# Delta rule: the order of two masked copies of a chunk's inverse, and a second semaphore between them

## What was changed

VectorE copies the turned half first and signals `x_ready` with it; the plain half follows and signals a new semaphore, `y_ready`. TensorE waits for `x_ready` ahead of `z_part`, as before, and from the third level on also for `y_ready` ahead of `p_part`.

```diff
@@ -1863,10 +1863,11 @@
                 w, n = j % 2, 2 * (LEVELS - 1) * j + 2 * (lv - 1) + u + 1
                 dve.wait_ge(S["p_ready"], n)
                 dve.sem_inc(S["seen"], 1)
-                if lv < LEVELS - 1:
-                    dve.copy_predicated(xx[w][u][:, 0, :, :], all_heads(mask[:, 0, lv, :]), by_head(ps[u][:, 1, :]))
                 dve.copy_predicated(xx[w][u][:, 1, :, :], all_heads(mask[:, 1, lv, :]),
                                     by_head(ps[u][:, 2, :])).then_inc(S["x_ready"], 1)
+                if lv < LEVELS - 1:
+                    dve.copy_predicated(xx[w][u][:, 0, :, :], all_heads(mask[:, 0, lv, :]),
+                                        by_head(ps[u][:, 1, :])).then_inc(S["y_ready"], 1)
 
             def new_state(j, u):
                 c, w = 2 * j + u, j % 2
@@ -2062,6 +2063,8 @@
                 pe.wait_ge(S["z_copied"], 2 * (LEVELS - 1) * j + 2 * (lv - 1) + u + 1)
                 if lv == 1 and c >= 2:
                     pe.wait_ge(S["o_step"], 2 * (c - 1))
+                if lv >= 2:
+                    pe.wait_ge(S["y_ready"], 2 * (LEVELS - 2) * j + 2 * (lv - 2) + u + 1)
                 for h in range(G_HEADS):
                     if lv < LEVELS - 1:
                         pe.matmul(blk(ps[u][:, 1, :], h), z[u][:, h, :], xx[w][u][:, 0, h, :], start=True, stop=True)
```

More of the change, by code:

```diff
@@ L1631, in delta_rule @@
                  "lowb_ready", "kT_turned", "qT_turned", "kT_copied", "qT_copied", "gram_ready", "attn_ready",
-                 "nega_ready", "attnT_ready", "x_made", "lv0_ready", "x0_ready", "x_ready", "z_ready", "z_copied",
+                 "nega_ready", "attnT_ready", "x_made", "lv0_ready", "x0_ready", "x_ready", "y_ready", "z_ready", "z_copied",
                  "p_ready", "w_ready", "w_copied", "vn_ready", "vn_copied", "o_ready", "state_ready", "o_step",
```

## The program it belongs to

```python
def _gdn_chunked(q, k, v, g, beta):
    ...
    decay = jnp.where(tril, jnp.exp(jnp.where(tril, diff, 0.0)), 0.0)
    a_mat = jnp.where(strict, jnp.einsum('bhncd,bhnsd->bhncs', kb, kc) * decay, 0.0)
    u = lax.linalg.triangular_solve(a_mat, vb, left_side=True, lower=True, unit_diagonal=True)
    w = lax.linalg.triangular_solve(a_mat, kb * jnp.exp(gcum)[..., None], left_side=True, lower=True, unit_diagonal=True)
    ...
    def step(S, xs):
        q_d, k_d, u_i, w_i, a_i, dec = xs
        v_new = u_i - jnp.einsum('bhcd,bhde->bhce', w_i, S)
        o = jnp.einsum('bhcd,bhde->bhce', q_d, S) + jnp.einsum('bhcs,bhse->bhce', a_i, v_new)
        S = S * dec[..., None, None] + jnp.einsum('bhcd,bhce->bhde', k_d, v_new)
        return S, o
```

## Baseline

| what | value |
|---|---|
| time, median of 3 runs | 3401.65 us (3400.82 to 3401.86) |
| the profiled execution: time, span | 3399.18 us, 3397.4 us |
| PE busy over the span | 2793.5 us (82%) |
| DVE busy over the span | 1900.4 us (56%) |
| ACT busy over the span | 1251.4 us (37%) |
| the pairs' stretch, 1386 to 1957 us: PE, DVE, ACT busy | 443.10, 316.14, 124.87 us of 571 |
| granted TensorE clock: that stretch, and 1631 to 1636 us in it | 0.95, 0.85 |

### One profiled run, no edit

One profiled execution on the slowest core, in us unless ns is written; L12 is line 12 of the kernel. 1 busy time (PEld: TensorE's weight loads), 2 busy tenths in 40 slices (PEclk: granted clock), 3 DMA queues, 4 the chain that ended last, 5 costly groups with the idle time before them and its releaser, 6 DMA issues. The chain is left out here.

```text
span 3397.4 us, 40584 instructions
## 1 busy us (share of the span) xinstructions
PE 2793.5 (82%) x15295; PEld 1864.8 (55%) x15295; DVE 1900.4 (56%) x3315; ACT 1251.4 (37%) x2102; POOL 422.7 (12%) x518
## 2 busy tenths in 40 slices
PE   6997999999998897777777848777787777877778
PEld 3443445654445555677777825455555554655555
DVE  3330111234555332656555448889887978979742
ACT  0000011221110001222222227676777675786763
POOL 0001000000003200223223321111000000000000
PEclk9998999999999898889999967888889888988889
DMA  3104222321121312111111066554334233321223
GB/s 98 58 34 115 94 93 87 106 75 56 56 82 43 103 38 76 38 32 32 32 32 32 26 145 171 154 130 124 101 92 106 56 84 91 85 55 56 84 66 109
DMA packets 259781, 267.14 MB, mean 79 GB/s; under 512 B 41071, under 2 KB 200495, under 8 KB 252418
## 3 DMA queue, kind: packets, MB, share of 16 engines
q1 hardware_dynamic: 247210, 238.87, 24.9%
q0 software_dynamic: 3840, 18.94, 1.8%
q10 hardware_dynamic: 8544, 6.83, 0.6%
HBM read 200.70 MB, written 63.98 MB: 78 GB/s over the span
## 5 line engine op out<-in xcount | busy, mean ns | idle before, releaser
L954 PE MATMUL ps_f<-hT,w_blk 128*128 128x512 f32 x1792 | 860.4, 615 | 19.9 <-DMA w_blk<-in_w_in 19.9
L954 PEld LDWEIGHTS ps_f<-hT,w_blk 128*128 128x128 f32 x1792 | 317.6, 193 | 302.5 <-issue 276.4
L2394 PE MATMUL ps_a<-kidxT,qi_tile 128*128 128x512 f32 (+3 forms) x1216 | 349.7, 429 | 133.7 <-DVE row_max L2689 77.9
L2505 ACT ACTIVATE relu<-ps_a 128x1024 f32<-128x1024 f32 (+5 forms) x352 | 276.5, 812 | 343.2 <-PE ps_a L2394 213.6
L2394 PEld LDWEIGHTS ps_a<-kidxT,qi_tile 128*128 128x128 f32 x1216 | 247.6, 220 | 216.3 <-DVE row_max L2689 96.4
L2612 DVE SCALAR_TENSOR_TENSOR score<-relu,val,score 128x1024 f32<-128x1024 f32 (+5 forms) x330 | 330.9, 1033 | 41.2 <-ACT relu L2505 33.1
L2417 PE MATMUL ps_a<-ident,logit 128*128 128x128 f32 x1088 | 167.4, 299 | 121.1 <-ACT relu L2505 56.5
L2408 PE MATMUL ps_a<-keyT,q_tile 128*128 128x512 f32 (+3 forms) x640 | 207.9, 455 | 59.5 <-ACT probT L2534 33.1
L2618 DVE TENSOR_SCALAR_CACHE_REDUCE hit_dve<-score,mids 128x384 bf16<-128x384 f32 (+6 forms) x182 | 255.2, 1402 | 0.3
L2514 ACT ACTIVATE hit_act<-score,mids 128x512 bf16<-128x512 f32 (+6 forms) x182 | 247.0, 1357 | 18.5 <-DVE half_delta L2663 17.5
L2689 DVE CUSTOM_DVE_ANT_0 logit<-ps_a,mask_bias 128x1024 f32<-128x1024 f32 (+7 forms) x192 | 170.9, 910 | 142.1 <-PE ps_a L2408 135.9
(11 more groups left out here) (445 smaller groups left out, 4237.5 us busy)
## 6 DMA issues: line engine op xcount, KB each, us to landing
w_out_blk<-in_w_out SPq DMA_DIRECT2D x272, 128.0 KB, 2.8
w_out_blk<-in_w_out SPq DMA_DIRECT2D x136, 256.0 KB, 3.0
featT<-out_stage SPq DMA_DIRECT2D x28, 1024.0 KB, 4.8
qi_tile<-featT SPq DMA_DIRECT2D x56, 256.0 KB, 4.8
qi_tile<-feat_low SPq DMA_DIRECT2D x56, 256.0 KB, 5.8
w_blk<-in_w_in SPq DMA_DIRECT2D x24, 512.0 KB, 5.3
feat_low<-raw SPq DMA_DIRECT2D x12, 1024.0 KB, 7.1
qkv_in<-featT SPq DMA_DIRECT2D x16, 768.0 KB, 7.8
```

The costliest lines, as they stand in the source:

```text
L954: last = pe.matmul(ps[:, n, :], w_blk[:, u, b, :], hT[:, b, cols(n)], start=(b == 0), stop=(b == KB - 1))
L2394: last = pe.matmul(ps[:, c - c0:e - c0], qi[:, part, h, :], keep["kidxT"][:, c:e], start=part == 0, stop=part == 1)
L2505: act.activation(relu[k % 2][:, 0:c1 - c0], ps_a[place["i", t, h, n] % 3][:, 0:c1 - c0], ACT.Relu).then_inc(S["relu_done"], 1)
```

## Timing with the edit

Run time went down by 0.84%.

The kernel takes 3378.16 us (median of 4 runs, 3372.49 to 3378.43) against 3401.32 us before (4 runs): 0.9916 of the time, 95% interval 0.9900 to 0.9931, so 23.2 us less. The two profiled executions have spans of 3376.3 and 3397.4 us, 21.1 us apart.

The account below looks back on a forecast made before the run. TensorE's waits for the second chunk's turned half were taken to bound the delta-rule stage: 3401.65 - 24.8 = about 3377 us, with 2 us from the clock cancelling 2.4 us of added waits; predicted 3376 us, range 3365 to 3386 us.

Parts of the forecast that it names:

- Which half is waited for, and where: Delta-rule stage: TensorE idles before the second chunk's `ps_g<-inv,neg_a`, which reads only the turned half; 40 times, 85.1 us.
- The saving per level: Second chunk's product in the delta-rule stage: turned copy and product start 0.62 us earlier, 40 times, 24.8 us saved.
- Nothing eats it on the way: Delta-rule stage: plain half done 0.7 us later but read over 1 us on; engine order unchanged, so no gain lost.
- The added waits: TensorE: 80 added waits, satisfied when reached; if each cost 0.03 us exposed, 2.4 us return.
- The clock: TensorE's products behind gaps: shorter gaps might spare or shift dips of roughly 1.4 us each; 2 us saved, the uncertain term.

## Afterwards

### Why the prediction was right, and where its parts were off

The main cause: in each level TensorE's next product for the second chunk of a pair needs only the turned half of that chunk's inverse, and it stood idle until VectorE had copied the plain half and then the turned one. With the turned half first and signalled at once, it starts one copy sooner. Its waits for that copy fell from 85.1 to 61.2 us, and the kernel went from 3401.32 to 3378.16 us. With the swap made for the second chunk alone the kernel took 3377.08 us against 3405.33 us for the kernel before on the same chip, 28.3 us less (0.9919); with it for the first chunk alone it took 3402.6 us. With the order swapped but one signal behind both copies it took 3407.87 us, at 1.0001 of before (0.9990 to 1.0011). So it needs both parts of the change, and only on the second chunk.

**Which half is waited for, and where.** The prediction said that the second chunk's turned half is what stops TensorE. That held. The first chunk's copies run while TensorE is at the second chunk's products; swapping them alone left the waits at 85.5 us.

**The saving per level: 0.62 us, 40 times, 24.8 us.** The sum of TensorE's waits fell by 23.9 us, 0.60 us a level. In 33 levels it came as forecast: each wait got 0.58 to 0.62 us shorter. But the forecast also held that all 40 waits were longer than 0.62 us, the shortest 1.15, and that each would give 0.62 us. In the kernel before three were of 0.31 or 0.32 us and, in the last pair, four of 0.62; those four are gone after the change, so they gave it all. In the last level of the other seven pairs it came otherwise. There TensorE waits for VectorE twice, first for the next pair's `qkv_tok` (L1830) and then for the turned half, and VectorE's work for the next pair lies between. Three pairs of the kernel before had this (start us, us, engine, instruction, idle before):

```profile
1580.27 1.16 PE L2056 MATMUL ps_g<-inv,neg_a 128*128 128x128 f32 x8 [2.27 <-DVE inv L1868]
...
1587.65 0.63 PE L2029 MATMUL ps_p<-ident,qkv_tok 128*128 128x128 f32 x4 [2.22 <-DVE qkv_tok L1830]
...
1589.49 1.16 PE L2056 MATMUL ps_g<-inv,neg_a 128*128 128x128 f32 x8 [0.31 <-DVE inv L1868]
```

Three others had a slow product in the level ahead, and a longer wait behind it:

```profile
1505.02 2.08 PE L2056 MATMUL ps_g<-inv,neg_a 128*128 128x128 f32 x8 [2.27 <-DVE inv L1868]
...
1512.86 0.63 PE L2029 MATMUL ps_p<-ident,qkv_tok 128*128 128x128 f32 x4 [1.17 <-DVE qkv_tok L1830]
...
1516.61 1.16 PE L2056 MATMUL ps_g<-inv,neg_a 128*128 128x128 f32 x8 [2.23 <-DVE inv L1868]
```

After the change, six of the seven pairs are like this:

```profile
1495.59 1.16 PE L2057 MATMUL ps_g<-inv,neg_a 128*128 128x128 f32 x8 [1.67 <-DVE inv L1866]
...
1502.44 0.63 PE L2030 MATMUL ps_p<-ident,qkv_tok 128*128 128x128 f32 x4 [1.69 <-DVE qkv_tok L1830]
...
1504.74 1.16 PE L2057 MATMUL ps_g<-inv,neg_a 128*128 128x128 f32 x8 [0.78 <-DVE inv L1866]
```

From product to product that is 9.22 us before without a slow product, 11.59 us before with one, and 9.15 us after. So where there was no slow product the level got 0.07 us shorter and not 0.62, and the wait for the turned half even grew, from 0.31 to 0.78 us; where there was one, and it was spared, that wait fell by 1.45 us. VectorE's own work is a part of it: from its first copy for the first chunk to its first copy for the second it took 4.31 us, 5.17 us and 4.85 us in the three cases, for the same instructions. Why it took longer in one timing than in another was not isolated. The seventh wait, of 1.15 us, is gone. Together the seven waits fell from 8.8 to 4.6 us, 4.2 us where seven times 0.62 is 4.3: that this part of the sum came out is luck.

**Nothing eats it on the way.** It was said that the plain half, now 0.7 us later, is read late enough. This held: TensorE has no idle time before the products that read it.

```profile
L2071 PE MATMUL ps_g<-z_part,inv 128*128 128x128 f32 x768 | 142.4, 278 | 0.0
L2070 PE MATMUL ps_g<-inv,z_part 128*128 128x128 f32 x640 | 126.7, 281 | 0.0
```

These are groups of the kernel after (busy us, mean ns, idle us before them), and the 0.0 at the end is the idle time. It was also said that nothing else would take the gain back. That missed a little: the waits for `qkv_tok` grew by 0.9 us in all. Before and after (us, times, longest):

```profile
PE ps_p L2029 <- DVE qkv_tok L1830: 11.3, 7, 2.2
```

```profile
PE ps_p L2030 <- DVE qkv_tok L1830: 12.2, 7, 2.0
```

**The added waits: 2.4 us.** The forecast put 0.03 us on each of 80 waits, a size that no run shows. It was too much: with the signals and waits added and the old order kept, the stretch from the first to the last masked copy took 562.1 us, the same as without them.

**The clock: 2 us saved.** This term was mis-sized. The stretch of the copies shrank by 31.8 us (562.1 to 530.3), and 23.0 us of it are shorter waits (23.9 less for the turned half, 0.9 more for `qkv_tok`). TensorE's busy time in it fell by 8.9 us (434.74 to 425.87) for the same 3441 matrix instructions, at a granted clock of 0.96 instead of 0.95. The product itself shows it, first before, then after the change (busy us, mean ns):

```profile
L2056 PE MATMUL ps_g<-inv,neg_a 128*128 128x128 f32 x768 | 119.0, 304 | 86.1 <-DVE inv L1868 85.1 <-DVE inv L1859 0.6 <-DVE state L1875 0.4
```

```profile
L2057 PE MATMUL ps_g<-inv,neg_a 128*128 128x128 f32 x768 | 112.0, 292 | 62.4 <-DVE inv L1866 61.2 <-DVE inv L1859 0.6 <-DVE state L1876 0.4
```

In the timeline before, 12 of the second chunk's products took 1.87 to 2.08 us instead of 1.16, always behind a gap; after, one took 2.08 us and one 1.42 us behind a gap, and in the first pair's last level the products of both chunks ran slowly back to back, 16 instructions in 3.53 us. During a slow product the granted clock was 0.50, which is the lower of its two levels, 1.2 GHz; for the one at 1634.48:

```profile
1634.48:1636.56 2.08, 2.08 (x9) 2.08 (x10) 0.00 (x0) 0.00 (x0) 1.39 (x2) 0.50 0.03 8
```

The spared dips, as such stretches at half clock are called here, are worth 7.0 us in this product alone and 8.9 us in all of TensorE's busy time, and some of the shorter waits above are theirs too. They come with the shorter gaps: the kernel with the swap on the second chunk alone has 426.19 us of busy time there, and the one with the old order and the added waits has 434.77. But the length of the gap alone does not decide. Before, some products behind 3.15 us ran at full speed and others behind 2.27 us did not. The Trainium skill, "TensorE: Matmul & The Clock Gate", Part 1 on the HAM clock gate, says that the window in which activity is watched is free-running and the effect is "run-variable"; by that rule, equal gaps can end in either state, and the trace agrees (2.08 us behind one gap of 3.15 us, 1.16 us behind another). From one execution to the next little of that variation shows in this stretch: the four kernels with the old timing (the one before, the swap on the first chunk alone, the order with one signal, the signals in the old order) had their slow products in the same levels, 12, 12, 11 and 12 of them.

**What was not foreseen: the sparse attention takes 9 us more.** The stage behind the copies went from 1443.3 to 1452.3 us with unchanged code, and the forecast had nothing for it. VectorE's and ScalarE's busy times there are equal (1119.72 and 1119.90; 952.53 and 952.53 us), and TensorE's is 6.6 us more (1083.90 to 1090.49). The difference comes in steps, the largest between 2370 and 2440 us of the kernel before. The same 112 VectorE instructions by the stretches before and after:

```profile
2370.00:2440.00 70.00, 53.80 (x304) 37.85 (x302) 59.17 (x112) 53.68 (x102) 6.28 (x7) 0.95 0.48 128
```

```profile
2341.20:2415.00 73.80, 57.61 (x307) 40.40 (x306) 59.31 (x112) 53.81 (x102) 6.28 (x7) 0.92 0.46 122
```

3.8 us more, as much as TensorE's busy time grew (53.80 to 57.61), at a lower granted clock, 0.92 for 0.95. It does not take a shorter stretch of copies to bring this about. With the order swapped but no earlier signal the copies took 560.5 us, as before, and the sparse attention still took 1450.1 us, with the same 73.8 us in this place. With the signals added in the old order it took 1443.7. And on the chip of these runs the unchanged kernel before varied by 14 us from run to run (3398.64 to 3412.57), though one trace of each kernel does not show where. So this stage has longer and shorter executions, and this step accounts for 3.8 of the 9 us; that the others have the same cause fits TensorE's busy time but was not isolated. What sends an execution one way or the other stays open.

So the forecast of 3376 us met 3378.16 because the sum's main term was right and, by luck, two errors stood against each other: 8.9 us from the clock in the stretch of the copies where the forecast took 2, and some 9 us given back later where it had nothing.

### What to carry to other kernels

When one engine writes two results back to back under one signal, look at which of the two the next instruction of the waiting engine reads: write that one first and signal it alone. It saves the distance between the starts of the two writes (0.62 us here) for each wait that ends there, and only on the chunk whose copies are exposed; where other work of the writer lies between, its changed timing can take nearly all of it (0.07 us was left in one level here); an order without its own signal, or a signal without the order, gives nothing. Before multiplying, list all the waits rather than a few of them, and look at the clock behind each: one slow product also lengthened a later wait.

### What the runs showed of the hardware

Two copies that each take 0.71 to 0.73 us by the trace start 0.62 us apart (1610.14 and 1610.76), so the earlier start is worth 0.62 us and not a copy's own duration. TensorE started 0.77 us after the turned copy's start, 0.05 us behind its end. An added semaphore wait that was met when TensorE reached it cost nothing measurable: 80 of them left a stretch of 562.10 us at 562.10. A product of eight instructions took 1.16 us at a granted clock of 1.00 and 2.08 us at 0.50, and in the last level of a pair TensorE's wait for the turned half was 2.23 us behind such a slow one and 0.31 us behind a fast one. A gain of 31.8 us in one stage came out as 21.1 us in the span, because a later stage with the same instructions took 9 us more; in the largest step of it, 3.8 us, the granted clock was 0.92 instead of 0.95.
